# Row gates by ScalarE scale instructions and one V remainder for two experts, in a dense-and-fetched expert layer

**Trace summary.** The page is one execution under the profiler, slowest core; times in us unless marked ns, Lnnn a source line. Parts: engine busy times, 40 slices in busy tenths (PEclk is TensorE's granted clock), DMA queues, the critical chain, the costliest instruction groups (busy, mean ns, idle before and its releaser), DMA issues. The chain is left out here.

```text
span 4742.3 us, 56322 instructions
## 1 busy us (share of the span) xinstructions
PE 4205.5 (89%) x21234; PEld 3405.6 (72%) x21234; DVE 3396.4 (72%) x6791; ACT 1668.4 (35%) x2868; POOL 784.0 (17%) x532
## 2 busy tenths in 40 slices
PE   6998888997899999999789689688736999999998
PEld 5544557996799999999533443457736999999997
DVE  2705633889799999999315315324997999999998
ACT  1111421108444444444221331322137444444443
POOL 0000000000333333333000000000000333333332
PEclk8996889879899999999896996899869999999999
DMA  4410003225999999999310000001017999999997
GB/s 191 155 53 9 1 18 112 88 99 174 374 419 408 403 409 402 406 406 401 122 44 0 1 36 0 1 36 67 1 57 257 421 418 408 408 403 405 405 403 290
DMA packets 234655, 1033.05 MB, mean 218 GB/s; under 512 B 15920, under 2 KB 117232, under 8 KB 126320
## 3 DMA queue, kind: packets, MB, share of 16 engines
q0 software_dynamic: 76032, 553.68, 29.1%
q1 hardware_dynamic: 158352, 475.76, 25.7%
HBM read 969.99 MB, written 59.39 MB: 217 GB/s over the span
## 5 line engine op out<-in xcount | busy, mean ns | idle before, releaser
L1227 POOL DMA_INDIRECT xT<-in_uv,rows x172 | 257.1, 1495 | 2826.2 <-POOLq L873 2383.6
L1227 POOL DMA_INDIRECT gbuf<-in_uv,rows x340 | 518.0, 1524 | 876.0 <-DVE hT L1394 806.2
L1394 DVE SCALAR_TENSOR_TENSOR hT<-gbuf,act,hT 128x1024 f32<-128x1024 f32 x336 | 416.9, 1282 | 6.0
L1379 DVE SCALAR_TENSOR_TENSOR gbuf<-gbuf,ht 128x1024 f32<-128x1024 f32 x340 | 402.1, 1220 | 4.5 <-DMA gbuf<-in_uv,rows 4.5
L99 PE MATMUL ps<-hT,ring 128*128 128x512 f32 (+1 forms) x624 | 334.2, 618 | 48.1 <-DMA ring<-in_wts 32.6
L1241 PE MATMUL ps<-h0h,U0h 128*128 128x384 f32 x1024 | 345.3, 337 | 9.6 <-DVE U0l L1353 9.6
L1241 PE MATMUL ps<-h1h,U1h 128*128 128x384 f32 x1024 | 344.3, 336 | 9.5 <-DVE U1l L1353 9.5
L1241 PE MATMUL ps<-h0h,U0l 128*128 128x384 f32 x1024 | 344.9, 337 | 0.0
L1241 PE MATMUL ps<-h0l,U0h 128*128 128x384 f32 x1024 | 344.6, 336 | 0.0
L1241 PE MATMUL ps<-h1h,U1l 128*128 128x384 f32 x1024 | 344.0, 336 | 0.0
L1241 PE MATMUL ps<-h1l,U1h 128*128 128x384 f32 x1024 | 343.6, 336 | 0.0
(11 more groups left out here) (324 smaller groups left out, 9430.4 us busy)
## 6 DMA issues: line engine op xcount, KB each, us to landing
ring<-in_u SPq DMA_DIRECT2D x128, 1024.0 KB, 13.1
ring<-in_v SPq DMA_DIRECT2D x128, 1024.0 KB, 9.3
ring<-in_wts SPq DMA_DIRECT2D x26, 2048.0 KB, 7.8
gates<-ring SPq DMA_DIRECT2D x24, 2048.0 KB, 9.0
ring<-gates SPq DMA_DIRECT2D x64, 768.0 KB, 16.0
xT<-in_ada_late SPq DMA_DIRECT2D x24, 1024.0 KB, 4.8
abuf<-in_ada_mid POOLq DMA_DIRECT2D x16, 1024.0 KB, 5.2
gbuf<-in_uv,rows POOLq DMA_INDIRECT x340, 10.5
```

Of the source, the lines that this page charges most:

```text
L1227: pool.indirect_dma_start(out=slots[m % GSLOTS], out_offset=None, in_=inp[f"uv{l}"], in_offset=bass.IndirectOffsetOnAxis(ap=rows[:, c:c + ...
L1379: v.scalar_tensor_tensor(u, u, 1.0, ht[:, m // P, :], ALU.mult, ALU.mult, accum_out=act4[:, n % 2, m % 2:m % 2 + 1]).then_inc(sem(n_ + "do ...
L1394: v.scalar_tensor_tensor(y, x, w, y, ALU.mult, ALU.add).then_inc(sem(n_ + "acc"), 1)
```

**Timings so far.**

| what | value |
|---|---|
| profiled execution, its time / span | 4744.1 us / 4742.3 us |
| busy over the span: PE, DVE, ACT | 89%, 72%, 35% |
| one steady step near 4000 us (start of up to the next start of up) | 16.54 us |
| the up product of one group in it (24 matmuls) | 4.2 us |
| gate multiplication of the fetched rows, L1385, one | 154 ns |
| gelu of the fetched rows, L1315, one | 204 ns |
| V remainder of one group, L1358, one | 1219 ns |
| V cast of one group, L1299, one | 1048 ns |

**Computes.**

```python
ue = u[idx]                                   # 16 chosen of 16384 experts, for each of 8 heads
a = gelu(einsum('td,thkd->thk', xb, ue))      # up
ve = v[idx]
return einsum('thk,thkd->td', g * a, ve)      # gate times gelu, down
```

**Change tried.** ScalarE multiplies the gelu by the gate, one column at a time, by two Identity instructions with a scale from SBUF, right after the gelu; VectorE's multiplication of both columns is gone. The subtraction that makes the low part of V is one VectorE instruction over both groups, so it waits for both casts, and the down product of either group waits for it.

```diff
@@ sync (loads of V)
-                        sp.wait_ge(sem(n_ + "vl"), NE * (i - 1))
+                        sp.wait_ge(sem(n_ + "vl"), i - 1)
@@ tensor, down(i), for k in range(NE)
                         pe.wait_ge(sem(n_ + "wl"), NE * i + k + 1)
-                        pe.wait_ge(sem(n_ + "vl"), NE * i + k + 1)
+                        pe.wait_ge(sem(n_ + "vl"), i + 1)
@@ scalar
+                def row_weights(n):
+
+                    act.wait_ge(sem(n_ + "rg"), n + 1)
+                    if n >= 2:
+                        act.wait_ge(sem(n_ + "acc"), 2 * (n - 1))
+                    for m in range(2):
+                        act.activation(act4[:, n % 2, 2 + m:3 + m], act4[:, n % 2, m:m + 1], ACT.Identity,
+                                       scale=gates[:, 2 * n + m:2 * n + m + 1]).then_inc(sem(n_ + "rw"), 1)
@@
                         row_gelu(2 * i + k)
+                        row_weights(2 * i + k)
                         round_w(i, k)
@@ vector
-                def rest_v(i, k):
-                    v.wait_ge(sem(n_ + "vh"), NE * i + k + 1)
-                    v.tensor_tensor(Vs[1][:, k, :], rawv[:, i % 2, k * D:(k + 1) * D], Vs[0][:, k, :].bitcast(F32),
+                def rest_v(i):
+                    v.wait_ge(sem(n_ + "vh"), NE * (i + 1))
+                    v.tensor_tensor(Vs[1][:], rawv[:, i % 2, :].rearrange("p (k n) -> p k n", k=NE), Vs[0][:].bitcast(F32),
                                     ALU.subtract).then_inc(sem(n_ + "vl"), 1)
@@ dots(n)
-                            v.wait_ge(sem(n_ + "rw"), n - 1)
+                            v.wait_ge(sem(n_ + "rw"), 2 * (n - 1))
@@ accs(n)
-                    v.wait_ge(sem(n_ + "rg"), n + 1)
-                    c = 2 * n
-                    v.tensor_tensor(act4[:, n % 2, 2:4], act4[:, n % 2, 0:2], gates[:, c:c + 2], ALU.mult)\
-                     .then_inc(sem(n_ + "rw"), 1)
-                    v.wait_ge(sem(n_ + "rw"), n + 1)
+                    v.wait_ge(sem(n_ + "rw"), 2 * (n + 1))
@@
-                    for k in range(NE):
-                        rest_v(i, k)
+                    rest_v(i)
```

**Forecast.** TensorE was taken as the limit in the steady stretch, busy 100.00 of 100 us. Waits at both layer ends, 4.2 us a layer or 8.4 for two, plus 4 us for a low clock, led to 4757 us, range 4750 to 4762.

**Outcome.** New time over old: 1.0031, so close to no change.

The changed kernel takes 4756.57 us (median of 7 runs, 4748.44 to 4762.79) against 4743.71 us of the kernel before (7 runs, 4729.91 to 4745.62): a ratio of 1.0031, 95% interval 1.0017 to 1.0044, so 8 to 21 us slower.

A forecast was written before the change was run, and what follows sets the result against it.

The forecast's parts named there:

- The middle of the layer: Steady steps between a layer's two ends: the saved VectorE work and the added ScalarE work were expected to change nothing.
- The tail: Last down product of each layer: waits for the remainder of both experts, starting 3.2 us later with nothing to hide it.
- The head: Start of each layer: both V remainders end after the second up product could, about 1 us of new wait.
- The low clock after the new idle time: Last down product after about 3.5 us idle: slowed by up to 3 us a layer, 6 in all, counted as 4.

**Why the prediction was right.**

**The main cause.** The changed kernel is slower because one VectorE instruction now makes the low part of V for both groups of experts, and in the last of the 64 steps of each layer TensorE has no other product in its order while it waits for it. The second group's cast cannot begin before the down product one step earlier has ended (one V buffer), then come the cast (1.04 us) and the remainder of both groups (2.29 us), and only then the last step's down product. TensorE's idle time there grew from 0.39 or 0.40 us to 3.55 in both layers. In the traces the two expert layers, each taken from the making of the low part of the tokens to the end of the last down product, are together 8.7 us longer than before, and 7.8 of that lie in these two tails. With the merged remainder alone the kernel took 4749.8 us against 4742.19, a ratio of 1.0019 (1.0007 to 1.0031), with the same 3.55 us twice; with the gate instructions alone it took 4740.45, a ratio of 1.0002 (0.9991 to 1.0012), with 0.51 and 0.52 us. (The ratios are not the quotients of these medians.)

**The middle of the layer was called free: right.** The forecast was that nothing comes of the saved VectorE work in the steady steps, as TensorE was busy for 100.00 of 100 us. After the change it is so again, with VectorE down from 97.89 to 95.55 us and ScalarE up from 45.51 to 51.23. With the last step's remainder alone split by group again, and the other 63 left as changed, the stretch from the first down product to the end of the last was 1.18 and 1.19 us longer than before, and the idle time at its end 1.17 and 1.19 us: the 63 steps cost nothing that the traces show.

**The tail, forecast at 3.2 us a layer: right.** The step was read from the row of the second cast: the remainder of both can begin only where that of the second group had begun. The idle time grew by 3.15 us, and the stretch from the start of the first down product to the end of the last by 3.2 us in the first layer. With the last step's remainder split by group again the idle time was 1.58 us, not 0.4, because in the changed kernel VectorE comes to that remainder 1.2 us later. Of this, 0.8 us come from waiting for the second cast in the step before. The other 0.4 come from the scale instructions on ScalarE, for which VectorE waits 0.32 us twice in the last step. The forecast did not have these waits; in the changed kernel itself the later second cast hides them.

**The head, forecast at 1 us a layer: mis-sized.** The forecast set the end of the two V remainders (3679.5) against the earliest end of the second up product (given as 3678.3; 3674.2 and 4.2 are 3678.4) in the second layer, and took the result for both layers. In the second layer a wait of 0.69 us is in the trace and the first down product is 0.8 us later. In the first it was 0.1 us, and the rows of the kernel before could have told so: its second up product took 6.6 us there, at a mean granted clock of 0.61, and its V remainders had ended 1.3 us before the first down product. Even the 0.8 us cannot be put down to the merged remainder with certainty: the kernel with the gate instructions alone is 1.6 us late at the same place, since its up product ran at a granted clock of 0.71. A wait of this size disappears in such a spread or adds to it by chance.

**The low clock after the new idle time, forecast at up to 3 us and counted at 2 us a layer: borne out in one layer of two, and too large.** In the second layer the first six matmuls after the idle time ran at half clock and took 2.90 us instead of 1.62; the stretch grew by 1.4 us more than in the first layer, where the same 3.55 us of idling was followed by full clock. The forecast's size came from the transposes at the end of the second layer of the kernel before, which stayed slow for some 6 us; here the granted clock was 0.50 for about 3 us of the product and then came back. The same transposes at the end of that kernel's first layer were slow for less than 4 us:

```profile
2289.95 0.68 PE L1282 MATMUL ps<-consts,ring 128*128 128x128 f32 x3 [3.09 <-ACT ring L1347]
...
2292.99 0.79 PE L1282 MATMUL ps<-consts,ring 128*128 128x128 f32 x3
...
2293.83 0.49 PE L1282 MATMUL ps<-consts,ring 128*128 128x128 f32 x3
```

That idling is what lowers the clock here fits the kernel in which 20 spare matmuls fill the wait: full clock throughout, and the stretch 1046.21 us in both layers against 1046.24 and 1047.74 with the wait empty. It is one trace, and an empty wait was followed by full clock as well in two cases of four, so the cause of the low clock is not shown beyond that. The Trainium skill, "TensorE: Matmul & The Clock Gate", section "What's actually happening", says that a gate sets the array's clock by how busy TensorE has been of late, to 1.2 GHz when idle. The second layer agrees; the first shows that an idle time of this length need not do it, and no run here shows what decides.

**The total came out closer than its terms.** The terms summed to 12.4 us for a forecast of 4757 us; the traces account for 8.7, and the measured medians differ by 12.9. The ratio's interval (8 to 21 us) holds the traced sum only near its lower end. The rest of the difference is not explained: before the first expert layer, which the change does not touch, the two traces differ by 4.0 us the other way, and with runs of one kernel up to 24 us apart one trace each cannot place it. So the agreement of the measured time with the forecast to a microsecond is partly luck.

**What to carry to other kernels.**

When two instructions become one, the new one waits for the later of the two inputs, and its first reader waits for the whole of it. In a pipelined loop another product may cover that; look at the first and the last round, where nothing does, and read from the trace of the kernel as it is when the later input arrives there. Merge in the rounds that have cover and keep the last one split; and where the engine that gains is not the one that sets the pace, there is little to gain from the merge at all. It also helps to ask which part of the reader needs the late input. Here a down product makes three products, and only the third reads the low part of V: in the changed kernel's first layer it starts 2.84 us after the first (2280.53 against 2277.69). With the wait for the low part placed there, and one for the high part in its stead, an estimate from the second layer's rows is an idle time of about 0.6 us in place of 3.55 (4713.23 and 2.84 are 4716.07; the remainder ends at 4716.63). No run here tries it.

**What the runs showed of the hardware that was not expected.**

Joining two subtractions of 1024 columns into one of 2048 saved 0.06 us. Back to back the two took 2.35 us in the kernel before, and the one takes 2.29. A single one of 1024 columns takes 1.22, so the second of two starts 1.13 us after the first, before the first has ended. The Trainium skill, "VectorE: DVE Perf Modes", section "The TRN2 errata — SBUF-src ops pay a fixed extra latency per instruction", gives (N + 151) / 0.96 ns for an addition of two float32 tensors. By that page an estimate is 1.22 us for N = 1024 and 2.29 for 2048, and the traces show 1.22 and 2.29 for single subtractions. The fixed part of that formula is 0.16 us by the same estimate; the 0.06 us saved here are less than half of it.

Two scale instructions of one column on ScalarE took 0.48 us as a pair, more than the 0.15 us of the one VectorE instruction that they replace. In a steady step they are done 0.77 us before VectorE uses their result; in the last step of a layer VectorE waits 0.32 us for each pair.

An idle time of 3.55 us was followed by half clock in the second layer and by full clock in the first, both in the changed kernel and in the one with the merged remainder alone (2.90 and 2.90 us against 1.62 and 1.62 for the same six matmuls). The second up product of a layer shows the same spread in the six kernels: after idle times of 4.0 to 4.8 us it ran below full clock in all six first layers (6.6 us at 0.61 in the kernel before), after 3.4 to 3.7 us in two of the six second layers (5.9 us at 0.71 with the gates alone).
